# Attention with two heads side by side in the matmul array, in a decoder step on one core

## The chip, the core and the metric

The kernel runs on one core of a Trainium2 chip. A core has a matmul engine (TensorE; PE in the profile, its weight loads PEld), a vector engine (VectorE, DVE), an activation engine (ScalarE, ACT), a general engine (GpSimd, POOL) and an engine that issues most of the DMAs (SyncE, SP). Each takes its instructions in the order of the program and waits for semaphores. The metric is the device time of one execution in microseconds. Matmul results go to PSUM, eight banks of 128 partitions x 512 float32, from where VectorE and ScalarE copy them.

## What is computed

One inference step (1024 prompt tokens and 8 sample tokens) of a decoder layer of width 1024. RMSNorm, one wide input projection, then four groups of heads that own a quarter of the width each; their outputs are multiplied by silu(z), projected and added to x; a final RMSNorm follows. Cut to the attentions, for the prompt:

```python
# forget group (FoX), 4 heads of 64: causal, with a cumulative log-forget bias
s = einsum(q, k) * 64 ** -0.5 + cq - ck;  p = softmax(where(kpos <= qpos, s, NEG));  o_a = p @ v
# NSA group, 4 query heads on 2 KV heads: three branches, each with its own k and v
s_c = q @ k_cmp * scale - slope * (qpos - cmp_end)      # compressed blocks of 64 tokens
s_s = q @ k_sel * scale - slope * (qpos - spos)         # selected blocks (all 16 here, causal)
s_w = q @ k_win * scale - slope * (qpos - wpos)         # the last 512 positions
o_b = g[0] * softmax(s_c) @ v_cmp + g[1] * softmax(s_s) @ v_sel + g[2] * softmax(s_w) @ v_win
# memory group, 4 heads: cross-attention into 256 memory tokens
o_m = softmax(q @ k_mem * scale) @ v_mem
# pool group: trailing means over 2, 4, 8, 16 positions, minus the token, a small map per group
y = x + (concat(o_a, o_b, o_c, o_m) * silu(z)) @ w_out
```

## The kernel before

Every engine's program is written out by hand in the order of `STEPS`; semaphores join them. The projections are 31 tiles of 128 output columns ("project", m = 0 to 30). Each weight tile is loaded by SP, split by GpSimd into a high and a low part (`split`, two 128x1024 operations) and multiplied in three passes (L469 to L471). GpSimd does the splits in a loop of pairs and otherwise builds constants. The result is transposed: features on partitions, tokens along the columns. ScalarE takes the lower and VectorE the upper 64 features out of PSUM (`take`), so that for queries and keys each head has a slot of its own in the tile `AUG`, on rows 0 to 63. "natural" transposes keys and values back (tokens on partitions) for the outputs and for the value products. "compress" and "pair" build the compressed keys and values from the caches.

Three steps "attend" hold the attentions: memory (0), forget (1), NSA (2: selected and windowed branch). Their work is cut into units (`UNITS`): one head, one tile of 128 queries and nk blocks of 128 keys (memory: two heads, 256 keys). There are 16 memory, 32 forget and 64 NSA units; nk is 1 to 8 for forget and the selected branch, 1 to 5 for the window. Per unit:

- `scores` (TensorE, L533, L545): one float32 product per four key blocks. Rows 64 and 65 of `AUG` carry the position bias, so the product uses 66 rows (memory: 64). Two DMAs from the forget sums (L1900, L1901) and one from rows that GpSimd prepared (L1918) fill those rows. Masks are added by a bf16 product with the identity (L548).
- `negmax` (VectorE, L1319; memory L1316), exponential with row sums (ScalarE, L1089; memory L1084).
- `transpose_p` (TensorE, L560): one transpose per key block into bank 4 or 5. Groups of four blocks with an even number are copied by VectorE (L1359), odd ones by ScalarE (L983).
- `weigh_v` (TensorE, L575, L584): P^T as the stationary operand (128 columns), V as the moving one (64 columns); output 128 queries x 64.
- `norm` (VectorE, L1329 to L1343): reciprocal of the sums and scaling, into `o_nat` (tokens on partitions).

TensorE's order is: scores of the first two units (four for memory); then for each u transposes(u), values(u-1), scores(u+2) (u+4). ScalarE's is exponential(u), then its copies of u-1 (u-3 in memory). VectorE's is its copies of u, norm(u-1), negmax(u+2).

In the last stage ("mix") each tile of 128 tokens is transposed (`turn`, L873, eight transposes), multiplied by silu(z) and projected; the sample's value products (L849) stand between. The sample's key scores are four products on 32 columns of the array each (L772 to L778). `pool_map` (L726) multiplies 64-row slices, four tiles with the upper and then four with the lower 64 rows.

A float32 product appears in the trace as two records, two passes over its columns; a transpose as one.

Of the kernel before, what the change touches and what calls it, by code (L numbers as in the profile page):

```python
# [29 lines left out]
P = 128  # L30
# [38 lines left out]
TILES += [("z", j, C_Z + 128 * j) for j in range(8)]  # L69
# [10 lines left out]
O_SLOT = [0, 2, 3, 1]  # L80


def attention_units():

    order = [7, 0, 6, 1, 5, 2, 4, 3]
    mem = [("mem", hp, i, 0, 2 * NMEM // P) for i in range(NQ) for hp in range(H // 2)]
    fox = [("fox", h, i, 0, i + 1) for i in order for h in range(H)]
    sel = [("sel", h, i, 0, i + 1) for i2 in range(0, NQ, 2) for h in range(H) for i in order[i2:i2 + 2]]  # L90
    win = [("win", h, i, max(0, i - WIN_T), min(i, WIN_T) + 1) for i2 in range(0, NQ, 2)
           for h in range(H) for i in order[i2:i2 + 2]]
    both = [u for a, b in zip(sel, win) for u in (a, b)]
    return mem, fox, both
# [6 lines left out]
for _u in UNITS:  # L101
    G0.append(G0[-1] + (_u[4] + 3) // 4)

# [15 lines left out]
         ("compress", 1), ("project", 17), ("compressed", 1), ("project", 18), ("cmp_scores", 0), ("natural", 17),  # L119
# [5 lines left out]
         ("sample_values", 0), ("mix", 0)]  # L125
PHASE = [(0, len(MEM_U)), (len(MEM_U), len(MEM_U) + len(FOX_U)), (len(MEM_U) + len(FOX_U), len(UNITS))]
# [7 lines left out]
def ahead(u):  # L134

    return 4 if UNITS[u][0] == "mem" else 2


def score_bank(u):
    return u % 4 if ahead(u) == 4 else 2 * (u % 2)  # L140


def prob_slot(u):

    return u % 4 * 512 if ahead(u) == 4 else u % 2 * 1024
# [7 lines left out]
def odd(g):  # L153
    return g // 2


def build(nc, x_p, x_s, c_fox, c_lf, c_nsa, st_win, st_pool, c_mem, ptab, mem_p, norm_g, w_in, b_f, pe_, w1,
# [3 lines left out]
    with ExitStack() as ctx:  # L161
# [25 lines left out]
        m_cmp = sb("m_cmp", [P, NQ, NCB], BF16)  # L187
        seen0 = sb("seen0", [P, NCB])
# [9 lines left out]
        KCa = sb("KCa", [DH + 2, 2, NCB])  # L198
# [17 lines left out]
        oTs = VS  # L216
        MH = sb("MH", [P, H])
# [17 lines left out]
        o_nat = OB[:, 0:8192].rearrange("p (g t c) -> p g t c", g=4, t=NQ)  # L235
# [94 lines left out]
        s_pv = sem("s_pv")  # L330
        s_on = sem("s_on")
        s_cst = sem("s_cst")
        s_pc = sem("s_pc")
        s_pb = sem("s_pb")
        s_v = sem("s_v")
# [22 lines left out]
        s_oT = sem("s_oT")  # L358
# [70 lines left out]
        def _(pe):  # L429
# [78 lines left out]
            def natural(m):  # L508
# [5 lines left out]
                for side, tiles in enumerate(halves):  # L514
                    out = job_a() if side == 0 else job_d()
                    for n, t in enumerate(tiles):
                        if what in ("memk", "foxk", "ks", "kw"):
                            slot = 4 + {"memk": 2 * TILES[m][1], "foxk": 2 * TILES[m][1], "ks": 0, "kw": 2}[what]
                            for a in range(2):
                                last = tr(out[:, n * P + a * DH:n * P + a * DH + DH],  # L520
                                          AUG[0:DH, slot + a, t * P:(t + 1) * P], ident[0:DH, 0:DH])
                        else:
                            last = tr(out[:, n * P:(n + 1) * P], XT[:, t * P:(t + 1) * P], ident[:, :])
                    last.then_inc(s_TA if side == 0 else s_TD, 1)

            def scores(u):
                what, h, i, k0, nk = UNITS[u]
                if u >= ahead(u):
                    pe.wait_ge(s_P, u - ahead(u) + 1)
                s0 = score_bank(u)  # L530
                if what == "mem":
                    for e in range(2):
                        last = mm(bk(s0)[:, e * NMEM:(e + 1) * NMEM], AUG[0:DH, 2 * h + e, i * P:(i + 1) * P],  # L533
                                  AUG[0:DH, 4 + 2 * h + e, 0:NMEM], start=True, stop=True)
                    last.then_inc(s_S, 1)
                    return
                rows = DH + 2
                slot = {"fox": 4 + h, "sel": 4 + h // 2, "win": 6 + h // 2}[what]
# [3 lines left out]
                for c in range(0, nk, 4):  # L542
                    n = min(4, nk - c)
                    inside = [b for b in masks if c <= b < c + n]
                    last = mm(bk(s0 + c // 4)[:, 0:n * P], AUG[0:rows, h, i * P:(i + 1) * P],  # L545
                              AUG[0:rows, slot, (k0 + c) * P:(k0 + c + n) * P], start=True, stop=not inside)
                    for b in inside:
                        last = mm(bk(s0 + c // 4)[:, (b - c) * P:(b - c + 1) * P], identb[:, :], masks[b][:, :],  # L548
                                  start=False, stop=(b == inside[-1]))
                last.then_inc(s_S, 1)  # L550

            def transpose_p(u):
                nk = UNITS[u][4]
                pe.wait_ge(s_P, u + 1)
                for c in range(0, nk, 4):
                    g = G0[u] + c // 4
                    if g >= 2:
                        pe.wait_ge(s_cA if g % 2 else s_cD, odd(g - 1) if g % 2 else even(g - 1))
                    for b in range(c, min(c + 4, nk)):
                        last = tr(bk(4 + g % 2)[:, (b - c) * P:(b - c + 1) * P],  # L560
                                  PP[:, prob_slot(u) + b * P:prob_slot(u) + (b + 1) * P], ident[:, :])
                    last.then_inc(s_pT, 1)

            def weigh_v(u):
                what, h, i, k0, nk = UNITS[u]
                if even(G0[u + 1]):
                    pe.wait_ge(s_cD, even(G0[u + 1]))
                if odd(G0[u + 1]):
                    pe.wait_ge(s_cA, odd(G0[u + 1]))
                if u >= 2:  # L570
                    pe.wait_ge(s_on, u - 1)
                for b in range(nk):
                    if what == "mem":
                        e, t = b // 2, b % 2
                        last = mm(bk(6 + u % 2)[:, e * DH:(e + 1) * DH],  # L575
                                  PP[:, 2048 + prob_slot(u) + b * P:2048 + prob_slot(u) + (b + 1) * P],
                                  nat[:, t, 256 + (2 * h + e) * DH:256 + (2 * h + e + 1) * DH],
                                  start=(t == 0), stop=(t == 1))
                        continue
                    t = k0 + b  # L580
                    v = {"fox": nat[:, t, 256 + h * DH:256 + (h + 1) * DH],
                         "sel": nat[:, t, 384 + (h // 2) * DH:384 + (h // 2 + 1) * DH],
                         "win": vw[:, t, (h // 2) * DH:(h // 2 + 1) * DH]}[what]
                    last = mm(bk(6 + u % 2)[:, 0:DH],  # L584
                              PP[:, 2048 + prob_slot(u) + b * P:2048 + prob_slot(u) + (b + 1) * P], v,
                              start=(b == 0), stop=(b == nk - 1))
                last.then_inc(s_pv, 1)

            def attend(u0, u1):
# [15 lines left out]
                if even(G0[u1]):  # L605
# [1518 lines left out]
```

## Time and profile before

| | |
|---|---|
| median of 3 runs | 984.52 us (976.42 to 1015.97) |
| profiled execution | 987.1 us, span 985.4 us |
| mean granted clock of TensorE | 0.942 |
| busy: TensorE, VectorE, ScalarE, GpSimd | 902.0, 390.3, 259.7, 179.6 us |
| attention to memory, forget, NSA | 38.9, 91.3, 167.7 us |

The profile is that of one execution; its time is 0.3% above the median of the runs. Busy times are unions of an engine's records. The records of TensorE overlap, because products are pipelined: what a product costs in a row of them is read from the starts, not from the durations. The granted clock is 1.00 at 2.4 GHz and 0.50 at 1.2 GHz.

### The profile page before, as it was taken

To read this page: it belongs to the slowest core of one execution; us is meant where nothing else is said; L and a number is where in the kernel's file an instruction comes from. 1 tells how busy PE (TensorE), PEld (TensorE's weight loads), DVE (VectorE), ACT (ScalarE), POOL (GpSimd) and SP (SyncE) were. 2 spreads that over 40 slices of the span, in tenths; PEclk is the share of its full clock that TensorE was granted. 3 is DMA by queue.
4 is the path that set the end of the run, shared out by engine and by line. 5 is a ranking of instruction groups with operands and counts; after the bars stand their busy time and mean duration, and the time that the engine had idled before them with its cause. 6 is when DMAs were issued, how large, how long until landed. Compare 5 with 4: busy or idle time off the path is not lost.

```text
span 985.4 us, 15452 instructions
## 1 busy us (share of the span) xinstructions
PE 902.0 (92%) x5751; PEld 780.0 (79%) x5751; DVE 390.3 (40%) x801; ACT 259.7 (26%) x567; POOL 179.6 (18%) x112
## 2 busy tenths in 40 slices
PE   4799998979999879799999999999999999789997
PEld 3698898976778879699967777779998879657775
DVE  3812532123664201212136666763722114433433
ACT  3603521122442102201124344430112224221111
POOL 4737913330000301111110000002331110000000
PEclk9989999986999899897969999999999999889999
DMA  7520012235302234220220000001124546355541
GB/s 225 152 66 1 1 23 58 72 88 153 150 1 62 66 109 122 58 82 22 86 65 1 1 1 1 1 1 47 45 79 128 148 123 192 87 186 188 162 128 45
DMA packets 110403, 79.51 MB, mean 81 GB/s; under 512 B 27235, under 2 KB 104306, under 8 KB 110258
## 3 DMA queue, kind: packets, MB, share of 16 engines
q1 hardware_dynamic: 108876, 77.73, 26.4%
q10 hardware_dynamic: 1456, 0.82, 0.4%
q8 instruction: 46, 0.75, 0.3%
q14 instruction: 25, 0.20, 0.1%
HBM read 68.81 MB, written 13.85 MB: 84 GB/s over the span
## 4 chain that ended last, share of the span: by engine, by line
PE 78%; DVE 6%; SPq 5%; DMA 4%; issue 3%; ACT 2%; POOL 2%; ACTq 0%; POOLq 0%; DVEq 0%
PE PS L469 13%; PE PS L471 13%; PE PS L470 13%; PE PS L545 9%; PE PS L584 9%; PE PS L560 6%; PE PS L635 3%; SPq L1856 3%; PE PS L533 2%; PE PS L849 2%; PE PS L763 2%; PE PS L575 1%; DVE stat L1319 1%; DMA PP<-in_nsa_w 1%; DMA WR<-in_w_mem_kv 1%
## 5 line engine op out<-in xcount | busy, mean ns | idle before, releaser
L469 PE MATMUL PS<-HH,WH 128*128 128x344 f32 (+2 forms) x824 | 284.1, 345 | 6.5 <-issue 2.3
L470 PE MATMUL PS<-HL,WH 128*128 128x344 f32 (+2 forms) x824 | 278.7, 338 | 0.0
L471 PE MATMUL PS<-HH,WL 128*128 128x344 f32 (+2 forms) x824 | 278.5, 338 | 0.0
L469 PEld LDWEIGHTS PS<-HH,WH 128*128 128x128 f32 x824 | 160.2, 194 | 18.3 <-issue 5.6
L1739 POOL TENSOR_TENSOR WH<-WR,onesc 128x1024 fp32r<-128x1024 f32 x31 | 61.3, 1978 | 618.1 <-PE PS L471 254.3
L470 PEld LDWEIGHTS PS<-HL,WH 128*128 128x128 f32 x824 | 160.3, 195 | 6.3
L471 PEld LDWEIGHTS PS<-HH,WL 128*128 128x128 f32 x824 | 159.9, 194 | 6.7
L545 PE MATMUL PS<-AUG 66*128 66x512 f32 (+3 forms) x288 | 120.0, 525 | 2.4 <-DVE OB L1455 1.4
L1089 ACT ACTIVATE PP<-PS,stat 128x1024 f32<-128x1024 f32 (+7 forms) x96 | 68.6, 714 | 155.2 <-DVE stat L1319 155.2
L1319 DVE TENSOR_REDUCE stat<-PS 128x1 f32<-128x1024 f32 (+7 forms) x96 | 69.4, 723 | 51.5 <-PE PS L548 50.5
L560 PE MATMUL PS<-ident,PP 128*128 128x128 f32 x472 | 76.2, 289 | 5.9 <-ACT PP L1089 5.7
L1741 POOL TENSOR_TENSOR WL<-WR,WH 128x1024 fp32r<-128x1024 f32 x31 | 79.8, 2573 | 2.4
L560 PEld LDWEIGHTS PS<-ident,PP 128*128 128x128 f32 x472 | 54.2, 148 | 28.0 <-issue 13.2
L584 PE MATMUL PS<-NAT,PP 128*128 128x64 f32 x576 | 73.7, 275 | 0.0
L584 PEld LDWEIGHTS PS<-NAT,PP 128*128 128x128 f32 x576 | 71.9, 198 | 0.1
L545 PEld LDWEIGHTS PS<-AUG 66*128 66x128 f32 x288 | 49.6, 204 | 27.3 <-issue 27.3
L635 PE MATMUL PS<-OB,PP 128*128 128x161 f32 x256 | 43.1, 336 | 10.9 <-DMA PP<-in_nsa_w 6.6
L1359 DVE COPY PP<-PS 128x512 f32<-128x512 f32 (+3 forms) x80 | 49.9, 624 | 4.6 <-PE PS L560 4.4
L635 PEld LDWEIGHTS PS<-OB,PP 128*128 128x128 f32 x256 | 41.8, 219 | 11.9 <-DMA PP<-in_nsa_w 7.3
L1292 DVE COPY VS<-PS 64x8 f32<-64x8 f32 x8 | 1.4, 170 | 108.8 <-PE PS L471 108.8
L983 ACT ACTIVATE PP<-PS 128x128 f32<-128x128 f32 (+4 forms) x83 | 35.7, 430 | 5.2 <-PE PS L560 5.0
L1710 DVE TENSOR_TENSOR PP<-PS,WR 128x1024 f32<-128x1024 f32 (+1 forms) x9 | 11.0, 1224 | 64.4 <-PE PS L471 43.4
(304 smaller groups left out, 939.5 us busy)
## 6 DMA issues: line engine op xcount, KB each, us to landing
WR<-in_w_in SPq DMA_DIRECT2D x26, 512.0 KB, 4.3
PP<-in_nsa_w SPq DMA_DIRECT2D x8, 1024.0 KB, 6.5
OB<-in_x_prompt SPq DMA_DIRECT2D x8, 512.0 KB, 6.9
out<-NAT SPq DMA_DIRECT2D x2, 2048.0 KB, 7.7
PP<-in_cache_fox_kv SPq DMA_DIRECT2D x32, 128.0 KB, 2.2
PP<-in_cache_nsa_kv SPq DMA_DIRECT2D x64, 64.0 KB, 1.9
PP<-in_state_nsa_win SPq DMA_DIRECT2D x16, 256.0 KB, 3.1
PP<-in_cache_mem_kv SPq DMA_DIRECT2D x16, 256.0 KB, 3.3
```

Source lines behind the costliest of these rows:

```text
L469: mm(out, lhs[0], rhs[0], start=(k == 0), stop=False)
L470: mm(out, lhs[0], rhs[1], start=False, stop=False)
L471: return mm(out, lhs[1], rhs[0], start=False, stop=(k == KC - 1))
L545: last = mm(bk(s0 + c // 4)[:, 0:n * P], AUG[0:rows, h, i * P:(i + 1) * P], AUG[0:rows, slot, (k0 + c) * P:(k0 + c + n) * P], start=True, ...
L560: last = tr(bk(4 + g % 2)[:, (b - c) * P:(b - c + 1) * P], PP[:, prob_slot(u) + b * P:prob_slot(u) + (b + 1) * P], ident[:, :])
L584: last = mm(bk(6 + u % 2)[:, 0:DH], PP[:, 2048 + prob_slot(u) + b * P:2048 + prob_slot(u) + (b + 1) * P], v, start=(b == 0), stop=(b == nk ...
L635: last = mm(bk(e)[:, 0:R_ALL + 1], w1s[:, n % 2, jj, e * P:(e + 1) * P], FT[:, j, :], start=(j == 0), stop=(j == NJ - 1))
L1089: act1(PP[:, c:c + nk * P], flat(score_bank(u), nk), ACT.Exp, bias=stat[:, k:k + 1], accum_out=stat[:, 16 + k:17 + k]).then_inc(s_P, 1)
L1319: v.tensor_reduce(stat[:, u % 8:u % 8 + 1], flat(score_bank(u), nk), AX.X, ALU.max, negate=True).then_inc(s_nm, 1)
L1359: v.tensor_copy(PP[:, o:o + blocks * P], bk(4)[:, 0:blocks * P]).then_inc(s_cD, 1)
L1739: g.tensor_tensor(hi_, WR[:, s, :, :], ones, ALU.mult).then_inc(s_wcp, 1)
L1741: g.tensor_tensor(lo_, WR[:, s, :, :], hi_.bitcast(F32), ALU.subtract).then_inc(s_split, 1)
```

## The change

A unit is now a pair of heads: 8 memory units (two query tiles each), 16 forget and 32 NSA units, the NSA units sorted by falling nk. Heads 2j and 2j+1 share a slot of `AUG`, on rows 0 to 63 and 64 to 127. Scores are 64-row products, one per head; the biases come as bf16 products of 3 rows (forget: the cumulative sum in three bf16 pieces, against ones) or 2 rows (NSA: the slope against the key position in two bf16 parts). Values are the stationary operand and P^T the moving one, so that outputs are 64 features of each head x 128 queries, the form that the last projection needs; `turn` goes. The reciprocal sums are spread over 64 columns per head by VectorE, transposed by TensorE, copied by ScalarE, and multiplied into the output by VectorE. Transposes use three banks (4 to 6), values and sums bank 7. The compressed scores, their output and the pooling maps take the same transposed form. GpSimd no longer builds the bias rows in the memory stage; it builds the NSA positions (`KB`, `SLB`) behind the last compression product. Keys of the selected and windowed branch are copied to both halves of `AUG`. The output chunks are reordered. The diff, cut to its core:

```diff
+    mem = [("mem", j, i2, 0, 4) for i2 in range(NQ // 2) for j in range(2)]
+    fox = [("fox", j, i, 0, i + 1) for i in range(NQ - 1, -1, -1) for j in range(2)]
+    nsa = [("sel", j, i, 0, i + 1) for i in range(NQ) for j in range(2)]
+    nsa += [("win", j, i, max(0, i - WIN_T), min(i, WIN_T) + 1) for i in range(NQ) for j in range(2)]
+    return mem, fox, sorted(nsa, key=lambda u: -u[4])
...
             def scores(u):
+                done = u - 2 if nk <= 4 and u and UNITS[u - 1][4] <= 4 else u - 1
+                if done >= 0:
+                    pe.wait_ge(s_P, 2 * (done + 1))
...
+                for c, n, e in parts:
+                    r = slice(e * DH, (e + 1) * DH)
+                    mm(bk(score_bank(u, e) + c // 4)[:, 0:n * P], q[r, i * P:(i + 1) * P],
+                       k[r, (k0 + c) * P:(k0 + c + n) * P], start=True, stop=False)
+                for c, n, e in parts:
...
+                    last = mm(bk(score_bank(u, e) + c // 4)[:, 0:n * P], one, bias, start=False, stop=not inside[c])
...
+            def turn_p(u):
+                pe.wait_ge(s_P, 2 * (u + 1))
+                for g, e, c in groups(u):
+                    if g >= 3:
+                        pe.wait_ge(s_cD if g % 2 else s_cA, even(g - 2) if g % 2 else odd(g - 2))
...
             def weigh_v(u):
+                pe.wait_ge(s_cD, even(G0[u + 1]))
+                pe.wait_ge(s_cA, odd(G0[u + 1]))
+                if u:
+                    pe.wait_ge(s_on, u)
...
+                        mm(bk(7)[e * DH:(e + 1) * DH, 0:wide * P], v, p_, start=(b == 0),
+                           stop=(b == (1 if what == "mem" else nk - 1)))
+                pe.wait_ge(s_rb, u + 1)
+                for a in range(wide):
+                    last = tr(bk(7)[:, (2 + a) * P:(3 + a) * P], sums_at(u)[0][:, a * P:(a + 1) * P], ident[:, :])
                 last.then_inc(s_pv, 1)
 
             def attend(u0, u1):
-                n = ahead(u0)
-                for u in range(u0, u0 + n):
-                    scores(u)
-                for u in range(u0, u1):
-                    transpose_p(u)
-                    if u > u0:
-                        weigh_v(u - 1)
-                    if u + n < u1:
-                        scores(u + n)
-                weigh_v(u1 - 1)
+                for u in range(u0, u1 + 1):
+                    if u < u1:
+                        scores(u)
+                    if u0 <= u - 1:
+                        turn_p(u - 1)
                         weigh_v(u - 1)
...
# ScalarE
             def attend(u0, u1):
+                for u in range(u0, u1 + 1):
                     if u < u1:
+                        for e in range(2):
+                            act.wait_ge(s_nm, 2 * u + e + 1)
...
+                                last = act1(PP[:, c:c + nk * P], flat(score_bank(u, e), nk), ACT.Exp,
                                             bias=stat[:, k:k + 1], accum_out=stat[:, 16 + k:17 + k])
                             last.then_inc(s_P, 1)
+                    if u0 <= u - 1 < u1:
+                        for g, e, c in groups(u - 1):
                             if g % 2:
...
+                                copy(turned_p(u - 1, e, c, n), bk(4 + g % 3)[:, 0:n * P]).then_inc(s_cA, 1)
+                    if u - 1 >= u0:
+                        w = 2 * P if UNITS[u - 1][0] == "mem" else P
+                        act.wait_ge(s_pv, u)
+                        copy(sums_at(u - 1)[1][:, 0:w], bk(7)[:, 2 * P:2 * P + w]).then_inc(s_rt, 1)
...
# VectorE
             def attend(u0, u1):
+                for u in range(u0, u1 + 1):
+                    if u < u1:
+                        negmax(u)
+                    if u0 <= u - 1 < u1:
+                        spread_sums(u - 1)
+                        for g, e, c in groups(u - 1):
+                            if g % 2 == 0:
+                                n = min(4, UNITS[u - 1][4] - c)
+                                dve.wait_ge(s_pT, g + 1)
+                                if u - 2 >= u0:
+                                    dve.wait_ge(s_pv, u - 1)
+                                v.tensor_copy(turned_p(u - 1, e, c, n), bk(4 + g % 3)[:, 0:n * P]).then_inc(s_cD, 1)
+                    if u - 1 >= u0:
                         norm(u - 1)
...
# VectorE, the forget sums
-                    v.tensor_scalar(OB[0:H, 1024:2048], OB[0:H, 0:1024], -1.0, None, ALU.mult).then_inc(s_c, 1)
+                    link(v.tensor_scalar(rest, OB[0:H, 0:1024], -1.0, None, ALU.mult))
+                    for a in range(2):
+                        link(v.tensor_copy(piece[a], rest))
+                        link(v.tensor_tensor(rest, rest, piece[a], ALU.subtract))
+                    v.tensor_copy(piece[2], rest).then_inc(s_c, 1)
...
# GpSimd
-            with pool.Fori(4, NT // 2) as it:
+            with pool.Fori(4, 9) as it:
+                split_pair(it)
+            pool.wait_ge(s_w1u, 8)
+            for n, pattern in enumerate(([[8, 128], [0, 8]], [[0, 128], [1, 8]])):
+                link(g.iota(KBF[0:64, n, :], pattern=pattern, base=0, channel_multiplier=0,
+                            allow_small_or_imprecise_dtypes=True))
+                for r in (slice(0, 32), slice(32, 64)):
+                    link(g.tensor_scalar(KBF[r, n, :], KBF[r, n, :], ident[r, r.start + n:r.start + n + 1], None, ALU.mult))
+            link(g.tensor_tensor(KB[0:64, :], KBF[0:64, 0, :], KBF[0:64, 1, :], ALU.add))
+            for h in range(H):
+                last = g.memset(SLB[0:64, h * P:(h + 1) * P], SLOPES[h])
+            last.then_inc(s_kb, 1)
+            with pool.Fori(9, NT // 2) as it:
                 split_pair(it)
...
# TensorE, the last stage
                 for t in range(NQ + 1):
-                    if t + 1 < NQ:
-                        turn(t + 1)
```

## Rows read from the trace of the kernel before

**Rows 1.** Busy time by stage: stretch, length, each engine (records), granted clock, DMA.

```profile
89.50:128.40 38.90, 38.89 (x256) 32.49 (x256) 22.76 (x54) 21.40 (x73) 35.65 (x16) 1.00 0.00 1
...
221.70:313.00 91.30, 89.91 (x560) 68.73 (x560) 50.54 (x120) 34.71 (x88) 0.00 (x0) 0.92 0.24 82
...
497.00:664.70 167.70, 162.71 (x1064) 128.10 (x1064) 107.41 (x302) 64.44 (x176) 4.25 (x2) 0.94 0.04 11
```

**Rows 2.** Timeline of TensorE, forget stage: start, length, line, operands, count.

```profile
256.16 0.22 PE L548 MATMUL PS<-m_diag,identb 128*128 128x128 bf16 x1
256.22 0.93 PE L560 MATMUL PS<-ident,PP 128*128 128x128 f32 x7
256.99 1.67 PE L584 MATMUL PS<-NAT,PP 128*128 128x64 f32 x14
258.50 1.72 PE L545 MATMUL PS<-AUG 66*128 66x512 f32 x4
260.05 0.22 PE L548 MATMUL PS<-m_diag,identb 128*128 128x128 bf16 x1
```

**Rows 3.** Busy time by stretch, the beginning of the forget stage.

```profile
221.70:236.80 15.10, 15.10 (x36) 8.33 (x37) 4.87 (x5) 4.04 (x8) 0.00 (x0) 0.50 0.66 191
```

**Rows 4.** Timeline of TensorE, the sample's key scores on 32 columns each.

```profile
761.59 0.62 PE L772 MATMUL PS<-NAT 128*32 128x512 f32 x1
761.60 0.62 PE L773 MATMUL PS<-NAT 128*32 128x512 f32 x1
...
762.05 0.59 PE L772 MATMUL PS<-NAT 128*32 128x512 f32 x1
```

**Rows 5.** Busy time by stretch of L726 alone: length, PE (records), PEld, clock.

```profile
703.30:703.84 0.54, 0.49 (x4) 0.49 (x5) 1.00 0.00 0
703.84:704.24 0.40, 0.40 (x10) 0.40 (x9) 1.00 0.00 0
```

**Rows 6.** Timeline of TensorE, memory stage.

```profile
101.20 1.13 PE L533 MATMUL PS<-AUG 64*128 64x256 f32 x4
102.26 0.66 PE L560 MATMUL PS<-ident,PP 128*128 128x128 f32 x4
102.75 1.00 PE L575 MATMUL PS<-NAT,PP 128*128 128x64 f32 x8
```

**Rows 7.** Groups by line and shape, VectorE: busy us, mean ns, idle before.

```profile
L1359 DVE COPY PP<-PS 128x512 f32<-128x512 f32 x62 | 42.4, 684 | 4.3 <-PE PS L560 4.1
...
L1319 DVE TENSOR_REDUCE stat<-PS 128x1 f32<-128x1024 f32 x8 | 9.8, 1225 | 18.9 <-PE PS L548 18.9
...
L1319 DVE TENSOR_REDUCE stat<-PS 128x1 f32<-128x128 f32 x12 | 3.4, 283 | 0.7 <-PE PS L548 0.7
```

**Rows 8.** Groups by line and shape, ScalarE.

```profile
L1089 ACT ACTIVATION_READ_ACCUMULATOR PP<-PS,stat 128x1 f32 x96 | 18.5, 193 | 0.0
...
L983 ACT ACTIVATE PP<-PS 128x512 f32<-128x512 f32 x23 | 13.6, 593 | 4.9 <-PE PS L560 4.8
L1089 ACT ACTIVATE PP<-PS,stat 128x1024 f32<-128x1024 f32 x8 | 8.9, 1114 | 32.5 <-DVE stat L1319 32.5
...
L1089 ACT ACTIVATE PP<-PS,stat 128x128 f32<-128x128 f32 x12 | 4.4, 367 | 16.1 <-DVE stat L1319 16.1
```

**Rows 9.** Busy time by stretch, a pooling map and the compressed scores.

```profile
703.30:707.00 3.70, 3.70 (x33) 3.39 (x32) 2.62 (x3) 1.80 (x3) 3.37 (x2) 1.00 0.00 1
450.90:460.60 9.70, 9.70 (x66) 9.66 (x65) 1.36 (x3) 2.37 (x3) 4.24 (x2) 0.73 0.01 2
```

**Rows 10.** Timeline of GpSimd's constants and split, TensorE at projections 17 and 18.

```profile
98.48 2.85 POOL L1794 TENSOR_SCALAR AUG<-AUG 2x1032 f32<-2x1032 f32 x1
...
398.44 2.36 POOL L1741 TENSOR_TENSOR WL<-WR,WH 128x1024 fp32r<-128x1024 f32 x1
...
426.95 0.43 PE L469 MATMUL PS<-HH,WH 128*128 128x344 f32 x1
...
439.44 0.43 PE L469 MATMUL PS<-HH,WH 128*128 128x344 f32 x1
```

More of the change, by code:

```diff
@@ L68 @@
          ("pool", 0, C_POOL), ("pool", 1, C_POOL + 128)]
-TILES += [("z", j, C_Z + 128 * j) for j in range(8)]
+TILES += [("z", j, C_Z + 128 * (0, 1, 6, 7, 2, 3, 4, 5)[j]) for j in range(8)]
 NT = len(TILES)
@@ L101, with groups @@
 for _u in UNITS:
-    G0.append(G0[-1] + (_u[4] + 3) // 4)
+    G0.append(G0[-1] + 2 * ((_u[4] + 3) // 4))
+def groups(u):
+    return [(G0[u] + n, e, c) for n, (e, c) in
+            enumerate((e, c) for e in range(2) for c in range(0, UNITS[u][4], 4))]
 STEPS = [("item", 0), ("item", 1), ("item", 2), ("item", 3), ("project", 0), ("item", 4),
@@ L541, in scores @@
                     masks[0] = m_win
[L542 to L549, printed above, removed]
@@ L550, in scores @@
-                last.then_inc(s_S, 1)
[L552 to L561, printed above, removed]
+                parts = [(c, min(4, nk - c), e) for c in range(0, nk, 4) for e in range(2)]
@@ new lines, in scores @@
+                inside = {c: [b for b in masks if c <= b < c + 4] for c in range(0, nk, 4)}
+                for c, n, e in parts:
+                    r = slice(e * DH, (e + 1) * DH)
+                    mm(bk(score_bank(u, e) + c // 4)[:, 0:n * P], q[r, i * P:(i + 1) * P],
+                       k[r, (k0 + c) * P:(k0 + c + n) * P], start=True, stop=False)
+                for c, n, e in parts:
+                    h = 2 * j + e
+                    if what == "fox":
+                        r = slice(32 * h, 32 * h + 3)
+                        one, bias = onesb[r, :], BT[r, c * P:(c + n) * P]
+                    else:
+                        r = slice(32 * e, 32 * e + 2)
+                        one, bias = SLB[r, h * P:(h + 1) * P], KB[r, (k0 + c) * P:(k0 + c + n) * P]
+                    last = mm(bk(score_bank(u, e) + c // 4)[:, 0:n * P], one, bias, start=False, stop=not inside[c])
@@ new lines, in scores @@
+                for c, n, e in parts:
+                    for b in inside[c]:
+                        last = mm(bk(score_bank(u, e) + c // 4)[:, (b - c) * P:(b - c + 1) * P], identb[:, :],
+                                  masks[b][:, :], start=False, stop=(b == inside[c][-1]))
+                last.then_inc(s_S, 1)
+            def turn_p(u):
[3 more added lines that the diff above has]
+                        pe.wait_ge(s_cD if g % 2 else s_cA, even(g - 2) if g % 2 else odd(g - 2))
+                    for b in range(c, min(c + 4, UNITS[u][4])):
+                        p0 = prob_slot(u) + e * 1024 + b * P
+                        last = tr(bk(4 + g % 3)[:, (b - c) * P:(b - c + 1) * P], PP[:, p0:p0 + P], ident[:, :])
```

365 lines of the change are left out of this document (171 added, 194 removed).

## Prediction

> **What bounds the kernel now.** I read the stages first: the busy time of each engine in the three attention stages (memory, forget, NSA). TensorE is busy for 38.9 of 38.9, 89.9 of 91.3 and 162.7 of 167.7 us [rows 1]; together they last 297.9 us, and VectorE and ScalarE are busy for 38 to 64% of each. So in all three the matmul queue sets the end, and VectorE and ScalarE work in its shadow. The reader should keep the last half in mind: the change moves that shadow.
>
> The timeline of one forget unit (one head, seven key blocks) gives TensorE's prices [rows 2]. Seven transposes of P start 0.77 us before the first value product: 0.11 each. Fourteen value records (two passes per block) take 1.51: 0.108 each, 0.216 per block. The scores, two passes over 512+384 columns, take 1.55 until the mask: 0.865 ns per column and pass, 0.221 per block. A bf16 mask takes 0.06. A unit is 0.547 us per block + 0.06, so two heads of n blocks cost 1.094n + 0.12. Over all units: forget 2 x (1.094 x 36 + 0.96) = 80.7, NSA (66 blocks, 16 entries) 148; memory is 16 x (0.886 + 0.44 + 0.864 + 0.22) = 39 (the 0.22 below). Sum 268 against 297.9 measured. The other 29 are waits, edges and the clock: forget runs its first 15.1 us at half the granted clock (1.2 GHz) [rows 3], and NSA's mean clock is 0.94 [rows 1].
>
> **The change on TensorE.** A unit is now two heads. Scores use 64 rows per head, in the upper and lower half of the array; values become the stationary operand, 64 columns per head, and P^T (128 columns) moves.
>
> Do two such products run at once? For columns, yes: the sample's key scores issue into four column groups 0.01 us apart, and the next pass of the first starts 0.46 us later, the time of one 512-column pass, not of four [rows 4]. For rows, the pooling map is two runs of 64-row products, first the upper, then the lower half; where both are under way ten records touch 0.40 us, where only one is, four touch 0.54 [rows 5]. So I take full concurrency: scores 0.221n per pair (before 0.442n), values 0.221n (before 0.432n). Transposes stay at 0.22n. New: the bf16 bias, 0.06n side by side (0.12n in sequence); one transpose of the sums, 0.11 (0.22 for memory). Masks stay, 0.12.
>
> Also new are changes of the array's shape. Before, forget and NSA use the full array; memory goes to 64 rows and back in each unit, and pays for it: its four score passes last 1.06 instead of 4 x 0.221, and the four transposes behind them 0.49 instead of 0.44 [rows 6]. That is 0.22, and part of the way in lies ahead of these rows, so I take 0.15 for one change. A new unit has five (64-row scores, 32-row bias, full, 64-column values, full), one of them inside a wait: 4 x 0.15 = 0.6. Nothing and 1.2 are the ends.
>
> **The wait that decides.** TensorE's new order is scores(u), transposes(u-1), values(u-1), scores(u+1). ScalarE does both exponentials of u *before* its copies of the transposes of u-1; VectorE does both maxima of u before its copies of u-1. Values(u-1) need those copies. So between scores(u) and values(u-1) lies a chain: maximum of the first head, exponential twice, ScalarE's copies. For n = 8 [rows 7, 8]: 1.225 + 2 x (1.114 + 0.1 of the 0.193 accumulator read that does not overlap) + 2 x 0.593 + about five hand-overs of 0.05 = 5.1 us. Only the transposes, 1.76 us, cover it. Before, one unit more was in flight and the copies of a unit did not stand behind the next unit's exponentials. For n = 1: 0.283 + 2 x 0.467 + 0.28 + 0.25 = 1.75; in between I go linearly by the same rows, n = 4 at 3.1, n = 5 at 3.7 (there VectorE's two maxima, about 0.45 of sums and two 0.684 copies are later), 6 and 7 at 4.0 and 4.55.
>
> A cycle is this wait plus what TensorE does outside it: 0.221n + 0.06n + 0.221n + 0.12 + 0.11 + 0.6 = 0.50n + 0.83. For n = 8, 7, ... 1: 9.9, 8.9, 7.8, 7.0, 5.9, 5.0, 4.0, 3.1; before, 8.9, 7.8, 6.7, 5.6, 4.5, 3.4, 2.3, 1.2. Every size is dearer, the small ones most. Forget: 2 x 51.7 = 103. NSA: 103 + 2 x (18.0 + 4 x 7.03) = 196. Memory, 8 units: scores 0.886, wait 0.69 + 4 x 0.57 + 0.59 + 0.25 = 3.8, values 0.886, sums 0.22, three shape changes 0.45: 6.2, so 50. Sum 349 against 268: +81 at full clock. Of the 29 us of waits and half clock before I carry 20 over (half clock stretches only TensorE's half of a cycle): 369, **+71**.
>
> **The other edits.** The 64 transposes of the outputs in the last stage go; at 0.11 [rows 2] that is 7.0 us, of which eight stand ahead of other waits: -6. The pooling maps (3.7 us, twice) become full 512-column products, two at once, 8 passes of 0.443: 3.5 in all, with the changes of shape -3.5. The compressed scores, 9.7 us, go to half: -4.8 [rows 9]. The bf16 pieces of the forget sum are five more VectorE operations over 1024 columns, about 1 us each (the maximum over as many takes 1.225 [rows 7]), ahead of the semaphore that SP's next weight load stands behind; split and projection 10 queue behind that load: +4 (0 to 6). The position rows move from GpSimd's idle time to behind the last compression product, at 426.95, and ahead of the split for projection 18, which now starts at 439.44 [rows 10]: four scalings of 2.85, and two iotas, an addition and small fills, which no row shows at that size, taken as 4.5 together: 16 us. Then the split, an operation of 2.36 [rows 10] and a shorter one, 4.3: ready at 447.3, +8 (+4 to +12). The load for projection 20 waits for that split too, but projection 18 covers it. The duplicate key copies on ScalarE and VectorE hide under a projection. Sum -2.
>
> **Sum.** 987.1 (profiled execution; span 985.4) + 71 - 2 = 1056; that execution is 0.3% above the median of 984.5. I say **1055 us**. Its own range is 1015 to 1100: shape changes at nothing give 1023, at twice the price 1084, and the GpSimd bounds 4 either way.
>
> **Rivals.**
> *TensorE stays the bound* (faster). If the wait were covered, a unit would cost 0.72n + 0.98: forget 68, NSA 126, memory 28, sum 222 against 268, so 987 - 47 - 2 = 938. For it speaks the low load of the other engines [rows 1]. Against it speaks the queue order: the waits sum to 54 + 103 + 30 = 187 us, and the result turns only if they shrink by more than a third. 8%. The Trainium skill, TensorEngine Tiling, Theoretical Speedup, promises up to 2x for sides of 64 or less, which leads here; its section Performance Considerations adds that the evacuation of PSUM is not sped up and may become the bottleneck, which leads to my forecast. No run of before shows either for attention.
> *Part of the wait is covered*, and it comes out within 2%, some 985: that needs two thirds of what the first rival needs, with the same evidence against it. 9%.
> *The clock.* Between scores and values there would be only transposes and idling for up to 5 us. If that holds attention at 1.2 GHz, as in forget's start [rows 3], TensorE's 161 us outside the waits double: 1055 + 150 = 1205; half of the time, 1130. Against: memory attention ran at full clock throughout [rows 1]. 13%.
> *It doesn't do what it says.* If the 64-row and 64-column products of these shapes run one after the other, 204 pairs of blocks cost 0.5 us more each and memory 14: 1171. Against it [rows 4, 5]: 5%.
> *Forecast:* 65%.
>
> **Range and chances.** 990 to 1150: below it lie the fast rival and some of the middle case, above it the serial case and most of the clock case, about 2 in 10 together. Faster by over 2% (what a measurement of this kernel can tell from no change) 0.08, within 2% 0.09, slower 0.83.
>
> **What would show it.** Right: TensorE's busy share of attention falls to some 60 to 70%; value products wait for ScalarE's or VectorE's copies, 2 to 3 us at eight blocks; forget over 100 us, NSA over 190, memory about 50; last stage some 6 shorter; TensorE waits some 8 us for GpSimd ahead of projection 18. Wrong: value products that start right behind the transposes, or score pairs whose passes follow one another.

## The result and the profile after

The changed kernel takes 1113.7 us (median of 4 runs, 1106.1 to 1119.1) where the kernel before takes 982.1 beside it: 1.136 times as long, 95% interval 1.125 to 1.146; the ratio leaves out one slow execution of the kernel before (1016.0 us). The forecast was 1055 and slower; the time lies 59 us above it, inside the range of 990 to 1150. The profiled execution took 1111.2 us, with a span of 1109.5 and a mean granted clock of 0.859 (before: 985.4 and 0.942).

Busy time by stage of the changed kernel (memory attention, the stretch to forget, forget attention, the stretch to NSA, NSA attention, the rest). Columns: stretch, length, busy us (records) of TensorE, its weight loads, VectorE, ScalarE, GpSimd, then granted clock, DMA share, GB/s.

```profile
88.90:139.40 50.50, 32.84 (x208) 21.07 (x208) 21.57 (x47) 23.38 (x81) 4.32 (x3) 0.90 0.00 1
139.40:240.90 101.50, 84.31 (x513) 82.06 (x514) 27.33 (x46) 16.93 (x26) 25.60 (x12) 0.89 0.24 58
240.90:353.40 112.50, 79.38 (x624) 49.84 (x624) 44.69 (x103) 37.93 (x104) 0.00 (x0) 0.88 0.20 67
353.40:549.90 196.50, 163.14 (x1041) 155.96 (x1040) 36.42 (x56) 29.93 (x50) 47.63 (x25) 0.89 0.26 76
549.90:798.20 248.30, 193.39 (x1192) 122.52 (x1192) 100.74 (x270) 70.92 (x207) 4.24 (x2) 0.67 0.03 7
798.20:1109.50 311.30, 285.40 (x1773) 233.51 (x1772) 117.92 (x189) 64.80 (x105) 35.43 (x16) 0.96 0.41 123
```

Against [rows 1], memory goes from 38.9 to 50.5 us, forget from 91.3 to 112.5, NSA from 167.7 to 248.3: 113 us of the 124 between the two spans. The stretch between memory and forget was 93.3 and is 101.5, that between forget and NSA was 184.0 and is 196.5, the rest was 320.7 and is 311.3. In forget TensorE is busy for 79.4 us where it was for 89.9, VectorE for 44.7 (50.5), ScalarE for 37.9 (34.7): two of the engines have less to do and ScalarE 3 us more, and the stage is 21 us, nearly a quarter, longer. NSA also runs at a clock of 0.67 where it had 0.94.

The costliest groups of the page show the waits: line, engine, operation, operands, count, then busy us, mean ns, idle us just before them and what ended most of it.

```profile
L485 PE MATMUL PS<-HH,WH 128*128 128x344 f32 (+2 forms) x824 | 285.8, 347 | 18.3 <-POOL WL L1779 10.6
...
L592 PE MATMUL PS<-ident,PP 128*128 128x128 f32 x472 | 82.9, 322 | 37.2 <-DVE AUG L1389 27.0
...
L613 PE MATMUL PS<-AUG,NAT 128*64 128x128 f32 (+1 forms) x640 | 63.0, 353 | 48.0 <-DVE AUG L1389 43.2
```

TensorE idles 48.0 us ahead of value products (L613) and 37.2 ahead of transposes of P (L592), in both mostly for VectorE's copies of transposes out of PSUM (43.2 and 27.0), and 10.6 ahead of projection 18 for GpSimd's split (L1779).

One cycle in forget at full clock (a cycle goes from one unit's first score product to the next one's): scores of a unit of seven blocks, then the transposes and values of the eight-block unit before it. Timeline: start, length, engine, line, operands, count, in brackets the idle time before and its releaser.

```profile
261.03 1.77 PE L567 MATMUL PS<-AUG 64*128 64x512 f32 x8
...
263.34 1.48 PE L592 MATMUL PS<-ident,PP 128*128 128x128 f32 x12
263.54 2.09 DVE L1339 TENSOR_REDUCE stat<-PS 128x1 f32<-128x896 f32 x2 [1.80 <-PE PS L580]
264.66 1.01 ACT L1104 ACTIVATE PP<-PS,stat 128x896 f32<-128x896 f32 x1 [3.25 <-DVE stat L1339]
...
265.66 1.01 ACT L1104 ACTIVATE PP<-PS,stat 128x896 f32<-128x896 f32 x1
...
265.88 1.28 DVE L1389 COPY AUG<-PS 128x512 f32<-128x512 f32 x2
...
266.62 0.66 PE L592 MATMUL PS<-ident,PP 128*128 128x128 f32 x4 [1.80 <-DVE AUG L1389]
266.66 1.24 ACT L996 ACTIVATE AUG<-PS 128x512 f32<-128x512 f32 x2
...
268.00 1.97 PE L613 MATMUL PS<-AUG,NAT 128*64 128x128 f32 x32 [0.73 <-issue]
...
270.16 0.70 PE L567 MATMUL PS<-AUG 64*128 64x512 f32 x2
```

The reader should follow one group of transposes. The first twelve are through by 264.8. But VectorE is in its two maxima until 265.6 and copies from 265.88 on; ScalarE is in its two exponentials and copies from 266.66 on. The last four transposes need a PSUM bank that VectorE frees only then (266.62). The last copy ends at 267.9, and the values start at 268.00. They take 1.97 us for 32 records, eight blocks of two heads; before, 14 records, seven blocks of one head, took 1.67 [rows 2]. The eight score records take 1.77 for seven blocks of two heads, where four took 1.72 for one head [rows 2]; the forecast was 1.55 and one change of shape of 0.15. So the products do run in pairs. TensorE is simply not given the operands.

### The profile page after: what moved, and what is told of

It is laid out like the page before. It is cut to its first block, busy times and chain, and to the rows that moved or that the text cites. A ratio compares the mean times of both kernels' runs of the same rounds, so it can differ in the third digit from the quotient of the medians.

```text
span 1109.5 us, 15437 instructions
## 1 busy us (share of the span) xinstructions
PE 903.7 (81%) x5755; PEld 727.2 (66%) x5755; DVE 383.9 (35%) x752; ACT 273.8 (25%) x624; POOL 164.1 (15%) x115
## 4 chain that ended last, share of the span: by engine, by line
PE 65%; DVE 14%; issue 8%; SPq 4%; DMA 4%; POOL 3%; ACT 2%; DVEq 0%; POOLq 0%
PE PS L485 12%; PE PS L487 11%; PE PS L486 11%; PE PS L613 8%; PE PS L567 7%; DVE AUG L1389 4%; DVE stat L1339 3%; PE PS L660 3%; PE PS L617 2%; PE PS L577 2%; SPq L1899 2%; PE PS L870 1%; PE PS L580 1%; PE PS L786 1%; DMA PP<-in_nsa_w 1%
## 5 line engine op out<-in xcount | busy, mean ns | idle before, releaser
L485 PE MATMUL PS<-HH,WH 128*128 128x344 f32 (+2 forms) x824 | 285.8, 347 | 18.3 <-POOL WL L1779 10.6
L485 PEld LDWEIGHTS PS<-HH,WH 128*128 128x128 f32 x824 | 161.7, 196 | 31.1 <-issue 11.3
L592 PE MATMUL PS<-ident,PP 128*128 128x128 f32 x472 | 82.9, 322 | 37.2 <-DVE AUG L1389 27.0
L1104 ACT ACTIVATE PP<-PS,stat 128x640 f32<-128x640 f32 (+7 forms) x96 | 67.8, 710 | 139.5 <-DVE stat L1339 123.1
L613 PE MATMUL PS<-AUG,NAT 128*64 128x128 f32 (+1 forms) x640 | 63.0, 353 | 48.0 <-DVE AUG L1389 43.2
L592 PEld LDWEIGHTS PS<-ident,PP 128*128 128x128 f32 x472 | 63.8, 166 | 47.0 <-DVE AUG L1389 42.5
L1339 DVE TENSOR_REDUCE stat<-PS 128x1 f32<-128x640 f32 (+7 forms) x96 | 65.1, 720 | 80.7 <-PE PS L580 80.7
L567 PE MATMUL PS<-AUG 64*128 64x512 f32 (+3 forms) x288 | 80.7, 680 | 9.7 <-ACT PP L1104 7.4
L613 PEld LDWEIGHTS PS<-AUG,NAT 128*64 128x64 f32 x640 | 48.0, 171 | 58.5 <-DVE AUG L1389 56.4
L1779 POOL TENSOR_TENSOR WL<-WR,WH 128x1024 fp32r<-128x1024 f32 x31 | 78.2, 2523 | 2.4
L567 PEld LDWEIGHTS PS<-AUG 64*128 64x128 f32 x288 | 33.4, 260 | 37.9 <-issue 28.1
L660 PE MATMUL PS<-OB,PP 128*128 128x161 f32 x256 | 43.2, 336 | 11.5 <-DMA PP<-in_nsa_w 7.0
L996 ACT ACTIVATE XT<-PS 128x128 f32<-128x128 f32 (+3 forms) x57 | 21.2, 372 | 118.0 <-PE PS L617 104.9
L1389 DVE COPY AUG<-PS 128x512 f32<-128x512 f32 (+3 forms) x80 | 47.8, 623 | 0.0
L996 ACT ACTIVATE AUG<-PS 128x128 f32<-128x128 f32 (+5 forms) x88 | 40.5, 460 | 10.6 <-PE PS L592 9.8
```

The lines of the kernel that those rows point to most:

```text
L485: mm(out, lhs[0], rhs[0], start=(k == 0), stop=False)
L567: mm(bk(score_bank(u, e) + c // 4)[:, 0:n * P], q[r, i * P:(i + 1) * P], k[r, (k0 + c) * P:(k0 + c + n) * P], start=True, stop=False)
L592: last = tr(bk(4 + g % 3)[:, (b - c) * P:(b - c + 1) * P], PP[:, p0:p0 + P], ident[:, :])
L613: mm(bk(7)[e * DH:(e + 1) * DH, 0:wide * P], v, p_, start=(b == 0), stop=(b == (1 if what == "mem" else nk - 1)))
L660: last = mm(bk(e)[:, 0:R_ALL + 1], w1s[:, n % 2, jj, e * P:(e + 1) * P], FT[:, j, :], start=(j == 0), stop=(j == NJ - 1))
L996: return act1(out, in_, ACT.Copy)
```

## The experiments

**E1, ScalarE's copies first.** In the diffs exps and copies are the two parts of ScalarE's loop over the units, written as generators that issue one operation at each step.

```diff
                 for u in range(u0, u1 + 1):
-                    for _ in exps(u) if u < u1 else ():
-                        pass
                     for _ in copies(u - 1) if u > u0 else ():
                         pass
+                    for _ in exps(u) if u < u1 else ():
+                        pass
```

> Only ScalarE's order changes: its copies of the transposes of unit u-1 stand ahead of the exponentials of u. Theory A, as the prediction put it (ScalarE's copies behind its exponentials come last): the wait then ends with VectorE's two maxima and two copies, at eight blocks 2.45 + 0.45 + 1.37 = 4.3 us in place of 5.1, at one block 1.3 in place of 1.75, so 48 units gain some 0.6 us each: about 30 us less, near 1085. Theory B (VectorE's copies behind its two maxima come last or equally late, as the profile's releasers say, and the next scores wait for the second exponential anyhow): forget and NSA do not move, only memory gains some 6 us: 1105 to 1115. Theory C (TensorE's own passes and changes of shape are what is dearer): no change at all.

Measured: 1085.1 us (1082.7 to 1091.9), 1.110 times the kernel before. The total is the one of theory A, the places are nearer to theory B: the large units do not gain. Stages of E1, forget and NSA, and one window unit of five blocks in this kernel and (second fence) in the changed one:

```profile
232.50:345.60 113.10, 84.84 (x624) 53.87 (x624) 44.68 (x103) 37.90 (x104) 0.00 (x0) 0.83 0.19 67
...
538.40:775.40 237.00, 181.49 (x1192) 115.55 (x1192) 100.80 (x270) 70.89 (x207) 4.24 (x2) 0.72 0.03 8
668.00:675.30 7.30, 5.03 (x48) 3.38 (x47) 3.80 (x9) 2.38 (x7) 0.00 (x0) 0.97 0.01 2
```

```profile
629.00:639.10 10.10, 8.76 (x48) 5.78 (x47) 3.79 (x9) 2.38 (x7) 0.00 (x0) 0.50 0.01 2
669.60:676.90 7.30, 5.03 (x48) 3.37 (x47) 3.79 (x9) 2.38 (x7) 0.00 (x0) 0.96 0.00 0
768.60:773.90 5.30, 4.19 (x24) 2.39 (x23) 2.13 (x8) 1.57 (x6) 0.00 (x0) 0.50 0.00 0
```

Forget is not shorter (113.1, at a clock of 0.83 where the changed kernel had 0.88), and a five-block unit takes 7.3 us in both. Memory loses 7.8 us (50.5 to 42.7). NSA loses 11.3, which theory B did not expect, all in units of up to four blocks, by shorter cycles (three blocks at full clock: 4.64 in place of 4.88) and by more of them at full clock; the rest lies in stretches that nothing was done to. The timeline of the unit of eight blocks in forget shows why the large units gain nothing:

```profile
259.73 0.66 PE L592 MATMUL PS<-ident,PP 128*128 128x128 f32 x4 [1.79 <-DVE AUG L1397]
260.42 0.60 ACT L996 ACTIVATE AUG<-PS 128x512 f32<-128x512 f32 x1 [2.29 <-PE PS L592]
```

The last four transposes still wait for the bank that VectorE frees behind its two maxima, and ScalarE's last copy waits for those transposes. So in large units VectorE's copies are as late as ScalarE's, and taking one of two equally late things away brings nothing. A total that fits is no proof of its terms.

**E2, both orders.** VectorE's (above) and ScalarE's (below); no work is added or left out.

```diff
                     if u < u1:
-                        negmax(u)
+                        negmax(u, [0])
                     if u0 <= u - 1 < u1:
-                        spread_sums(u - 1)
                         for g, e, c in groups(u - 1):
                             if g % 2 == 0:
...
+                    if u < u1:
+                        negmax(u, [1])
+                    if u0 <= u - 1 < u1:
+                        spread_sums(u - 1)
...
-                    for _ in exps(u) if u < u1 else ():
-                        pass
-                    for _ in copies(u - 1) if u > u0 else ():
-                        pass
+                    c, x = copies(u - 1) if u > u0 else iter(()), exps(u) if u < u1 else iter(())
+                    next(c, None)
+                    next(x, None)
+                    for _ in c:
+                        pass
+                    for _ in x:
+                        pass
```

> Both orders change, no work is added or left out. VectorE: first maximum of u, then its copies of u-1, then the second maximum; ScalarE: first copy of u-1, first exponential of u, remaining copies of u-1, second exponential. Theory (the wait made by the order of ScalarE and VectorE is the loss): adding up the row durations in this order gives memory 38, forget 87, NSA 166 at full clock in place of 48, 104, 198, so about 60 us less, 1050; and if the low clock of NSA came from those waits, up to 40 more, near 1010 to 1020. Rival (shape changes, or pairs that do not overlap): less than 15 us, above 1095.

Measured: 992.6 us (991.9 to 996.0), 1.015 times the kernel before, interval 1.009 to 1.021. So 121 of the 132 us are gone by order alone. Memory, forget, NSA and, in the last row, one window unit of five blocks:

```profile
89.90:129.10 39.20, 31.03 (x208) 19.93 (x208) 21.23 (x47) 22.68 (x81) 4.24 (x2) 0.91 0.00 1
...
228.60:319.60 91.00, 74.46 (x624) 47.96 (x624) 44.78 (x103) 38.96 (x105) 0.00 (x0) 0.92 0.24 83
...
514.70:680.40 165.70, 133.94 (x1192) 85.65 (x1192) 100.70 (x270) 74.09 (x207) 4.23 (x2) 0.97 0.04 11
583.50:589.40 5.90, 4.89 (x48) 3.33 (x47) 3.79 (x9) 2.60 (x7) 0.00 (x0) 1.00 0.00 0
```

39.2, 91.0 and 165.7 are the 38, 87 and 166 worked out from the same durations in the new order, and the stages before the change ([rows 1]: 38.9, 91.3, 167.7) to within 2 us. NSA's clock is 0.97 though TensorE was given nothing more to do. The same two units of forget as in the cycle above, in this kernel's timeline:

```profile
250.57 1.09 DVE L1350 TENSOR_REDUCE stat<-PS 128x1 f32<-128x896 f32 x1 [1.81 <-PE PS L580]
251.45 0.60 ACT L996 ACTIVATE AUG<-PS 128x512 f32<-128x512 f32 x1 [3.01 <-PE PS L592]
251.58 1.28 DVE L1399 COPY AUG<-PS 128x512 f32<-128x512 f32 x2
251.94 1.00 ACT L1113 ACTIVATE PP<-PS,stat 128x896 f32<-128x896 f32 x1
...
253.70 1.97 PE L613 MATMUL PS<-AUG,NAT 128*64 128x128 f32 x32 [0.73 <-issue]
...
253.89 1.01 ACT L1113 ACTIVATE PP<-PS,stat 128x896 f32<-128x896 f32 x1 [0.28 <-DVE stat L1350]
```

The copies start 0.9 and 1.0 us after the first maximum does, where it was 3.1 (ScalarE) and 2.3 (VectorE), and the values start 3.1 us after it instead of 4.5. The second exponential (253.89) now runs beside the values.

**E3, the waits filled.** Only forget and NSA; the results of the additional products are read by nobody.

```diff
                         turn_p(u - 1)
+                        if UNITS[u - 1][0] != "mem":
+                            pe.wait_ge(s_on, u - 1)
+                            for _ in range(10 + 4 * UNITS[u - 1][4]):
+                                mm(bk(7)[:, 384:512], identb[:, :], m_diag[:, :], start=True, stop=True)
                         weigh_v(u - 1)
```

> In the forget and NSA attentions TensorE gets 10 + 4n additional bf16 128-column products per unit between the transposes and the value products, 0.06 us each at full clock: 0.8 us at one block, 2.4 at eight, inside the wait; their results are read by nobody. Theory (the low clock of NSA, 0.66, follows from TensorE's idle waits, and costs some 45 of NSA's 247 us): the clock returns to 0.9 or more, NSA falls to about 205, forget by up to 8, in all about 1060. Rival 1 (the clock has another cause, as the supply of the whole chip, or waits were not what it follows): the clock stays, and the products at half clock make units longer: 1115 to 1150. Rival 2 (the clock costs nothing since TensorE waits anyhow): the clock rises and the time stays within 1 per cent.

Measured: 1094.9 us (1093.6 to 1102.5), 19 less than the changed kernel. Forget, NSA, a five-block and a two-block unit:

```profile
238.40:357.40 119.00, 100.33 (x1072) 74.59 (x1072) 44.69 (x103) 38.23 (x105) 0.41 (x1) 0.93 0.19 64
...
551.10:782.00 230.90, 188.92 (x2040) 143.28 (x2040) 100.76 (x270) 70.77 (x207) 4.23 (x2) 0.94 0.03 8
652.50:660.80 8.30, 6.44 (x79) 4.94 (x78) 3.79 (x9) 2.38 (x7) 0.00 (x0) 1.00 0.01 2
758.70:762.70 4.00, 3.49 (x42) 2.55 (x41) 2.13 (x8) 1.57 (x6) 0.00 (x0) 1.00 0.00 0
```

NSA's clock goes from 0.67 to 0.94 by products that do nothing, and NSA gets 17 us shorter, not 40, and forget 6.5 longer: the expectation filled too much. At five blocks the filled cycle is 8.3 us where the bare one at full clock is 7.3; at two blocks it is 4.0 against 5.3 at half clock. So with its waits filled TensorE gets the full clock here, and the low one costs time; E3's total alone would have put its price too low.

**E4, the position rows later.**

```diff
-            with pool.Fori(4, 9) as it:
+            with pool.Fori(4, 10) as it:
                 split_pair(it)
             pool.wait_ge(s_w1u, 8)
...
-            with pool.Fori(9, NT // 2) as it:
+            with pool.Fori(10, NT // 2) as it:
```

> GpSimd writes the bf16 position rows one pair of weight tiles later, behind the splits for projections 18 and 19 instead of ahead of them. Theory: the wait of 10.6 us ahead of projection 18 goes; behind it GpSimd had 9.7 us of idle before the split for projection 20, so of the 18.4 us of building some 9 come late there, but the attention's TensorE steps ahead of projection 20 cover part: 3 to 10 us less, 1104 to 1110. Rival (the wait for GpSimd hides a wait for something else, such as the load): no change.

Measured: 1098.1 us (1096.3 to 1101.3), 15.6 less. The stretch between forget and NSA is 182.3 us in place of 196.5; it was 184.0 before. GpSimd and TensorE of the changed kernel (timeline) show the wait:

```profile
470.91 1.61 POOL L1838 IOTA OB<- 64x1024 f32 x1 [42.02 <-PE PS L660]
472.62 5.78 POOL L1841 TENSOR_SCALAR OB<-OB,ident 32x1024 f32<-32x1024 f32 x2
...
488.74 0.64 POOL L1844 MEMSET OB<- 64x128 bf16 x4
489.34 1.89 POOL L1777 TENSOR_TENSOR WH<-WR,onesc 128x1024 fp32r<-128x1024 f32 x1
491.31 2.34 POOL L1779 TENSOR_TENSOR WL<-WR,WH 128x1024 fp32r<-128x1024 f32 x1
```

```profile
493.70 0.66 PE L485 MATMUL PS<-HH,WH 128*128 128x344 f32 x1 [10.57 <-POOL WL L1779]
```

The rows take 18.4 us of GpSimd (470.91 to 489.3) ahead of the split. Put later, they hold TensorE up nowhere in the stretch: none of its waits there is for GpSimd any more, and the gain is above the 3 to 10 us of the theory. The stretch is not free of loss: it is 1.7 us shorter than before the change, but the compressed scores in it are 5.1 shorter, so some 3 us are lost elsewhere in it. And 3.6 of the 14.2 us gained are not the wait of 10.6; E1, E2 and E3, with GpSimd's order as in the changed kernel, have 192.8, 195.1 and 193.7 in place of its 196.5, so that much is the spread between executions.

**E5, E2 and E4 together.**

> The two orders of e2 and the later position rows of e4 together. Theory (two separate losses, one in the attentions, one ahead of projection 18): they add, 992.5 - 14 = 978, within 1 per cent of the kernel before. Rival (the wait for GpSimd only moves on, to projection 20 or to the first NSA scores, as soon as the stage around it is shorter): 985 to 993.

Measured: 978.8 us (976.4 to 986.3), 1.001 times the kernel before, interval 0.998 to 1.004. The two losses add.

**E6, the sum's transfers behind a load.**

```diff
             load_w(9)
-            sp.wait_ge(s_c, 1)
-            for h in range(H):
-                sp.dma_start(BT[32 * h:32 * h + 3, :],
-                             CP[h:h + 1, :, :]).then_inc(s_aug, 16)
             for n in range(5):
                 load_w(10 + n)
...
+                if n == 0:
+                    sp.wait_ge(s_c, 1)
+                    for h in range(H):
+                        sp.dma_start(BT[32 * h:32 * h + 3, :],
+                                     CP[h:h + 1, :, :]).then_inc(s_aug, 16)
```

> e5, and SP issues the four transfers of the forget sum's bf16 pieces behind the load of the weights for projection 10 and three pairs instead of ahead of them. Theory (SP stands there for VectorE's five additional operations, and the weights are late by that): the stretch between memory and forget, 98.6 us in e2 against 92.7 before, loses about 6: 972. Rival (the stretch is longer for another reason, as the clock or the duplicate key copies): unchanged, 978.

Measured: 970.3 us (964.3 to 972.4), 0.990 times the kernel before, interval 0.985 to 0.994. The stretch between memory and forget falls from 100.9 us (E5) to 91.2; it was 93.3 before the change. What stood ahead of the load in the changed kernel, VectorE, then SP's queue, then TensorE:

```profile
172.33 0.68 DVE L1527 CAST AUG<-OB 4x1024 bf16<-4x1024 f32 x1
...
176.26 0.68 DVE L1529 CAST AUG<-OB 4x1024 bf16<-4x1024 f32 x1
```

```profile
176.97 3.00 SPq L1943 DMA_DIRECT2D KW<-AUG  x4
180.01 0.42 SPq L1878 DMA_DIRECT2D WR<-in_w_in  x1
```

```profile
190.56 1.09 PE L642 MATMUL PS<-ident,PP 128*128 128x128 f32 x4 [8.16 <-DMA PP<-in_cache_nsa_kv]
```

VectorE's five additional operations take 4.6 us, SP's four issues 3.0, and TensorE stands 8.2 us for the pairs that SP issues behind them.

**E7, the copies shared out anew**, on top of E6, with ScalarE's copies all ahead of its exponentials.

```diff
+ON_ACT = [a for u in range(len(UNITS)) for a in ([1, 1, 0, 1] if UNITS[u][4] > 4 else [1, 1])]
...
-                        if g % 2:
+                        if ON_ACT[g]:
...
-                            if g % 2 == 0:
+                            if not ON_ACT[g]:
```

> e6, and the copies of the transposes are shared out anew: with up to four blocks both groups of a unit go to ScalarE, above that three of the four (VectorE keeps the first group of the second head); ScalarE's copies stand ahead of its exponentials. Theory (VectorE, with two maxima, two copies, sums and the output in a unit of five blocks some 4.2 of the cycle's 5.9 us, is what a cycle now waits for): by the row durations forget loses 4 us and NSA 9 to 10: about 958. Rival (a cycle is set by the chain scores, maximum, exponential, next scores, and not by VectorE's load): less than 3 us, 969 to 972.

Measured: 954.3 us (948.6 to 966.3), 0.975 times the kernel before, interval 0.969 to 0.980. Forget and NSA:

```profile
217.50:301.20 83.70, 69.94 (x624) 44.75 (x624) 37.44 (x87) 44.62 (x120) 0.00 (x0) 0.98 0.26 90
...
480.30:636.10 155.80, 131.68 (x1192) 84.92 (x1192) 86.27 (x238) 84.52 (x239) 4.24 (x2) 0.99 0.04 11
```

Against E6 (90.4 and 165.7) that is 6.7 and 9.9 us, with 4 and 9 to 10 expected. In forget part of it is the clock: E6 ran the first unit at half clock (8.76 us), E7 at 0.96 (6.43). From the third unit on both run at full clock, E6 (first row) and E7:

```profile
236.70:308.20 71.50, 59.45 (x548) 38.83 (x547) 38.49 (x95) 33.08 (x93) 0.00 (x0) 1.00 0.16 63
232.70:301.20 68.50, 59.16 (x548) 38.85 (x547) 31.74 (x80) 38.41 (x109) 0.00 (x0) 1.00 0.17 67
```

So the copies bring 3.0 us in forget. Against the kernel before, forget is 7.6 us shorter and NSA 11.9, but that is not shown to be the gain of two heads side by side. The kernel before ran the first 15.1 us of forget at half clock [rows 3], and most of the first 23 us of NSA:

```profile
497.00:520.00 23.00, 22.25 (x82) 16.49 (x82) 8.66 (x19) 6.28 (x16) 4.25 (x2) 0.56 0.26 69
```

At full clock these stretches would have been some 7.6 and 10 us shorter (an estimate: half of 15.1, and half of the 20 us at half clock that a mean of 0.56 makes of 23.0, as TensorE was busy for nearly all of both), which leaves nothing of the gain in forget and 2 us in NSA. By cycles, a pair in E7 is cheaper than two heads before at seven blocks (6.72 and 7.16 us, against 7.78 by the prediction's 1.094n + 0.12), about even at five (5.48 against 5.59) and dearer below (three blocks 3.81 against 3.40, one 2.40 against 1.21).

## Why the prediction was right, and by how much it missed

*Pairs run side by side: right.* Besides the scores and values above, the pooling map's eight records now take 1.93 us where [rows 9] had 3.70 (both at full clock) and the compressed scores 4.61 where they had 9.70 (at clocks of 0.80 and 0.73). The serial rival falls. The Trainium skill, TensorEngine Tiling (Array Packing), PSUM Bottleneck, says that tiling speeds up TensorE but not the evacuation, and that after a fourfold speedup the copies out of PSUM may become the bottleneck. The trace agrees as to where it ended, but not in that the copies were too much: in forget VectorE is busy 44.7 and ScalarE 37.9 of 112.5 us. They came too late in their queues; E2 brought 121 us with the same copies.

*The wait that decides: right, in kind and size.* Cycles in us. Of the changed kernel, seven, two and one blocks at full clock are from forget, the others from NSA; of E2 and E7, seven blocks are from forget, the others from NSA.

| blocks | forecast | changed, full clock | changed, half clock | E2 | E7 |
|---|---|---|---|---|---|
| 7 | 8.9 | 9.13 | - | 7.80, 7.38 | 7.16, 6.72 |
| 5 | 7.0 | 7.35 (at 0.96) | 10.16 | 5.89 | 5.48 |
| 3 | 5.0 | 4.88 | - | 3.84 | 3.81 |
| 2 | 4.0 | 3.87 | 5.29 | 3.17 | 3.00 |
| 1 | 3.1 | 3.26 | 3.88 | 2.60 | 2.40 |

The forecast cycles are met within some 5% where the clock is full. So is memory (50 forecast, 50.5 measured). Where the prediction said that ScalarE's copies end the wait, E1 corrects it: VectorE's come at almost the same time. One sign was missed: TensorE was to be busy for 60 to 70% of the attentions, and is for 65, 71 and, at half clock for much of the stage, 78% in NSA.

*The clock: the term that was too small.* The sum carried 20 us for clock and waits and gave "half of the time at 1.2 GHz" to a rival. In NSA that rival came about in part. Seven of the eight five-block window units took 10.16 instead of 7.35: 7 x 2.81 = 19.7 us. The fifteen cycles of four blocks and less that can be read took 83.9 us, the same ones in E3 70.7, and there the filling costs next to nothing (three blocks at full clock: 4.88 in both): 13 more. These two make 33 of the 52 us by which NSA misses its 196. Another 12 lie in the six selected units of seven, six and five blocks, at clocks of 0.67 to 0.88: 61.0 us, against 49.2 by the cycles nearest to full clock (9.13, 8.11 and 7.35). Forget misses its 103 by 9.5, at a clock of 0.88; how much of that is clock was not worked out. The reason given against the rival, that memory before ran at full clock throughout, was weak: TensorE had no waits there (busy for 38.89 of 38.90 us [rows 1]).

*The other edits: three right, two too small.* The last stage was to gain 6 for the output turns and 3.5 for the pooling maps; it is 9.4 shorter (320.7 to 311.3). The compressed scores gave 5.1 for 4.8, at nearly the same clock. GpSimd's rows were put at 16 us and a wait of 8 (up to 12); they take 18.4 and the wait is 10.6, and E4 gains 15.6. The forget pieces were put at +4 (at most 6): VectorE's part, about 5, was right with 4.6, but SP's four issues of 0.75 us ahead of the load were left out; the stretch is 8.2 longer (4.7 to 6.2 in E1 to E4, with the same code there), and E6 gains 8.5. Together the stretches outside the attentions are +11 against a forecast of -2.

*The miss in one line.* Attention 411.3 against 369 forecast, +42, most of it clock; the rest +13. The rise is 132 us where 71 were forecast: the way and the cycles were right, the size was not. The measured 1114 lies nearer to the clock rival's 1130, which had a share of 13%, than to the forecast's 1055. It is above the sum's own range of 1015 to 1100, and only the width added for rivals (990 to 1150) takes it in. That much was luck.

*The rivals.* "TensorE stays bound" (938) was put at 8% because of the queue order. E7, which has that order mended along with E4 and E6, reaches 954, but the order was not all that stood against that rival. E7's attentions take 276.0 us (36.5, 83.7, 155.8) where the rival had 222, and a five-block cycle 5.48 where its 0.72n + 0.98 gives 4.58: part of the wait is left. E7 comes near 938 because the stretches outside the attentions are 17 us shorter than before, for which the rival had 2.

## What to carry to other kernels

When TensorE gets faster, write down for each helper engine in which order its queue serves the next unit and the last one: an operation that TensorE waits for now belongs ahead of one that it waits for later, and two engines that are late by the same amount must both be mended. An order costs nothing to change, so try it before giving up a design. Then price the clock at both levels for every stage in which TensorE will wait, compare stages at the same granted clock before calling one of them faster, and count each issue on a load queue that work is put ahead of.

## What the runs showed of the hardware

Units of one size ran steadily at either level of TensorE's clock. In the changed kernel seven of the eight five-block window units ran at 1.2 GHz (10.16 us each, TensorE busy for 8.76 of 10.1) and one, among them, at a granted clock of 0.96, nearly all of it 2.4 GHz (7.35 us, busy for 5.03 of 7.3). Two-block units kept 2.4 GHz in forget (3.9 us) and ran at 1.2 GHz in NSA (5.3). The one in forget, by stretch:

```profile
341.00:344.90 3.90, 2.45 (x22) 1.47 (x21) 1.68 (x6) 1.57 (x6) 0.00 (x0) 1.00 0.00 0
```

Shorter waits (E2: a mean of 0.97) and filled ones (E3: 0.94) both brought the full clock back to most of NSA. Why forget's small units kept it in the changed kernel and NSA's did not is open.
